# A decoder layer on eight cores: `w_in` kept by blocks, `w_up` staged from the seventh slot on, and the MLP's waits, banks and last rows set anew

### What is the reference?

```python
hn = (_rmsnorm(x, g_pre1) * (1.0 + sc1) + sh1).astype(dt)
z = jnp.einsum('bld,de->ble', hn, w_in).astype(f32)       # q, k, v, o, gates, u
h, C1, n1, m1 = _mlstm_sequence(qh, kh, vh, logf, igh, C0, n0, m0)
h = _rmsnorm(h, g_head) * jax.nn.sigmoid(heads(o))
p_out, buf1 = _pool_mixer(u, buf, pos0, w_pool, pool_scale)
mix = jnp.einsum('blm,md->bld', jnp.concatenate([h, p_out], -1), w_out)
x = x + ga1 * _rmsnorm(mix, g_post1)

hn2 = (_rmsnorm(x, g_pre2) * (1.0 + sc2) + sh2).astype(dt)
f = jnp.square(jax.nn.relu(jnp.einsum('bld,df->blf', hn2, w_up)))
f = jnp.einsum('blf,fd->bld', f, w_down)
x = x + ga2 * _rmsnorm(f, g_post2)
```

### What was edited?

It has two halves.

The mixer's half: `w_in` is kept as five blocks [block, k, column] in place of one row of 2560 columns, so that each block of `w_up` has the place of one block of `w_in` and waits for that block's last user alone. The first two blocks of `w_up` are staged and cast in the seventh slot; the last adaLN piece goes one slot earlier. All casts of `w_up` and `w_down` are POOL's now (ACT had a part of them). In the last slot `up` of MLP tile 0 starts ahead of the output projections, has 8 groups in place of 6, and stands between the other steps; the samples' readout is done behind it; `n` is transposed on PE and stored as four rows in place of a transposing store of single elements.

The MLP's half: the `down` sum starts once the first 23 rows of `f` blocks are there and waits for the others inside the sum; from tile 2 on `up` has banks 0 to 3 and `down` 4 to 7; the transpose of tile 2's rows stands inside the last `down` block of tiles 0 and 1; the last 128 rows are normed, added and stored in two halves of 512 columns.

```diff
-    w_in_t = sb("w_in_t", [128, 8, 2560], BF16); w_out_t = sb("w_out_t", [128, 8, D], BF16)
+    w_in_t = sb("w_in_t", [128, 5, 8, 512], BF16); w_out_t = sb("w_out_t", [128, 8, D], BF16)
...
+UPHOME = (2, 3, 0, 1, 4)
+UPFREE = (("v", 7, 1), ("o", 7, 1), ("qk", 7, 1), ("qk", 7, 3), ("u", 7, 1))
-UP7 = 12
+UP7 = 16
...
-    wup = [sb(f"wup{b}", [128, 8, 512], BF16, over=base + b * 8192) for b in range(5)]
+    wup = [sb(f"wup{b}", [128, 8, 512], BF16, over=base + UPHOME[b] * 8192) for b in range(5)]
...
         if blk < 5:
-            e.wait_ge(*at("full", "u", 7, 1))
+            e.wait_ge(*at("full", *UPFREE[blk]))
...
     def tensor_program(e):
...
-        readout(7, 0)
-        wo(6, 0)
-        hT_T(9)
-        readout(7, 1)
-        s_mix()
         for kk in range(2):
             e.wait_ge(*at("read", "hT", 8, kk))
         e.wait_ge(*at("upc", 0, 0)); e.wait_ge(*at("upc", 0, 1))
-        up(0, 0, T); up(0, 2, T)
+        up(0, 0, T)
+        wo(6, 0)
+        readout(7, 0)
+        up(0, 2, T)
+        e.wait_ge(*at("upc", 1, 0)); e.wait_ge(*at("upc", 1, 1))
+        up(0, 4, T)
+        readout(7, 1)
         wo(6, 1)
+        hT_T(9)
         hh(7, 0)
-        e.wait_ge(*at("upc", 1, 0)); e.wait_ge(*at("upc", 1, 1))
-        up(0, 4, T); up(0, 6, T)
+        up(0, 6, T)
         hh(7, 1)
-        s_wo()
+        last_n()
         e.wait_ge(*at("upc", 2, 0)); e.wait_ge(*at("upc", 2, 1))
         up(0, 8, T)
+        up(0, 10, T)
+        s_mix()
         wo(7, 0)
+        s_wo()
+        e.wait_ge(*at("upc", 3, 0)); e.wait_ge(*at("upc", 3, 1))
+        up(0, 12, T)
         s_sum(1)
-        up(0, 10, T)
         wo(7, 1)
+        up(0, 14, T)
...
             if blk == 2:
+                s_hT(1)
+            if blk == 4:
                 spread(5)
-            if blk == 3:
-                s_hT(1)
-        for t in range(2):
-            e.wait_ge(*at("f", t, 30))
...
                     for k in range(32):
+                        if cb == 0 and j == 0 and (k == 0 or k >= 24) and k % 2 == 0:
+                            e.wait_ge(*at("f", t, k or 22))
...
+                    if cb == 3 and t == 1 and j == 0:
+                        hT_T(10)
-        hT_T(10)
...
-            e.wait_ge(*at("f", t, 31 if t == TS else 30))
...
-                pv = take(e, "dn", t, j, n=2)
+                pv = take(e, "dn", t, j, n=2, b=4 + 2 * j)
                 for half in range(2):
                     for k in range(32):
+                        if t != TS and j == 0 and half == 0 and (k == 0 or k >= 24) and k % 2 == 0:
+                            e.wait_ge(*at("f", t, k or 22))
...
     def gpsimd_program(e):
...
+            if i == 6:
+                cast_up(0, 0); cast_up(0, 1)
+            if i:
                 residual("wo", i - 1, 0)
             history(i)
+            if i == 6:
+                cast_up(1, 0); cast_up(1, 1)
...
-            cast_down(cb, 0); cast_down(cb, 2)
+            for q in range(4):
+                cast_down(cb, q)
...
     def sync_program(e):
...
-            if 1 <= i < 7:
+            if 1 <= i < 6:
                 ada_piece(*late[2 * i - 1][1:])
+            if i == 6:
+                up_piece(0, 0); up_piece(0, 1)
...
+            if i == 5:
+                ada_piece(*late[11][1:])
+            if i == 6:
+                up_piece(1, 0); up_piece(1, 1)
...
-        up_piece(0, 0); up_piece(0, 1); up_piece(1, 0)
+        up_piece(2, 0); up_piece(2, 1)
...
-        e.dma_start(out=n_p.rearrange("h d -> d h"), in_=Cst[:, :, 128]).then_inc(*dsig("o_n", "o_n"))
+        e.wait_ge(*at("read", "nT"))
+        e.dma_start(out=n_p[:, :], in_=kws[0:4, :]).then_inc(*dsig("o_n", "o_n"))
```

### What did one profiled run look like?

The page is one execution under the profiler, slowest core; times in us unless marked ns, Lnnn a source line. Parts: engine busy times, 40 slices in busy tenths (PEclk is TensorE's granted clock), DMA queues, the critical chain, the costliest instruction groups (busy, mean ns, idle before and its releaser), DMA issues.

```text
span 950.3 us, 17797 instructions; the slowest of 8 cores (929.3 to 950.3 us)
## 1 busy us (share of the span) xinstructions
PE 790.7 (83%) x6210; PEld 538.7 (57%) x6210; DVE 383.9 (40%) x720; ACT 382.5 (40%) x785; POOL 213.6 (22%) x193
## 2 busy tenths in 40 slices
PE   0565778988999997838499989999899998998995
PEld 0333454645646755526387877567476583674852
DVE  0141653574465476722341025233343363442511
ACT  2154554756576676422553134234123232141311
POOL 3101280424245244623222030020000000000001
PEclk9877997999999999878699999999999999999998
DMA  8988946759567576677999333001022040120201
GB/s 211 294 257 229 305 137 213 246 98 167 204 211 250 174 235 236 211 141 232 307 290 293 119 109 115 1 25 69 22 78 78 23 136 21 56 79 22 68 1 45
DMA packets 83854, 142.80 MB, mean 150 GB/s; under 512 B 7510, under 2 KB 51222, under 8 KB 82726
## 3 DMA queue, kind: packets, MB, share of 16 engines
q1 hardware_dynamic: 83766, 141.65, 48.9%
HBM read 120.17 MB, written 21.92 MB: 150 GB/s over the span
## 4 chain that ended last, share of the span: by engine, by line
PE 64%; DMA 12%; DVE 6%; issue 5%; ACT 5%; SPq 4%; POOL 2%; another core or an unknown queue 0%; POOLq 0%; DVEq 0%; ACTq 0%
PE ps L577 20%; PE ps L663 18%; PE ps L300 7%; PE ps L637 6%; DMA stg<-w_up 5%; PE ps L306 4%; DMA stg<-w_ada 3%; PE ps L363 3%; DMA stg<-w_out 1%; PE ps L375 1%; ACT junk L682 1%; DVE ftmp L1097 1%; DVE fT L1319 1%; SPq L1667 1%; SPq L1582 1%
## 5 line engine op out<-in xcount | busy, mean ns | idle before, releaser
L663 PE MATMUL ps<-wdn,fT 128*128 128x512 bf16 x768 | 170.9, 384 | 16.4 <-DVE fT L1319 9.3
L663 PEld LDWEIGHTS ps<-wdn,fT 128*128 128x128 bf16 x768 | 75.3, 99 | 110.1 <-issue 23.7
L577 PE MATMUL ps<-hT,wup 128*128 128x256 bf16 (+1 forms) x1024 | 123.5, 284 | 16.8 <-ACT GA L839 8.7
L679 ACT ACTIVATE rl<-ps 128x512 f32<-128x512 f32 (+1 forms) x144 | 79.4, 555 | 125.6 <-PE ps L577 94.4
L1097 DVE SCALAR_TENSOR_TENSOR ftmp<-ps,stat,GA 128x1024 f32<-128x1024 f32 x32 | 41.0, 1282 | 217.3 <-ACT stat L726 217.2
L1440 POOL TENSOR_TENSOR stg<-stg,ftmp 128x1024 f32<-128x1024 f32 x16 | 37.9, 2368 | 388.0 <-DVE ftmp L1097 388.0
L1319 DVE TENSOR_TENSOR fT<-rl 128x512 bf16<-128x512 f32 x112 | 86.3, 786 | 95.6 <-ACT rl L679 95.6
L577 PEld LDWEIGHTS ps<-hT,wup 128*128 128x128 bf16 x1024 | 102.4, 101 | 36.2 <-issue 17.8
L577 PE MATMUL ps<-hTb,wup 128*128 128x256 bf16 x1024 | 116.6, 277 | 0.0
L577 PEld LDWEIGHTS ps<-hTb,wup 128*128 128x128 bf16 x1024 | 101.8, 99 | 14.2
L682 ACT ACTIVATE junk<-ps 128x1024 bf16<-128x1024 f32 x32 | 32.7, 1021 | 186.6 <-PE ps L663 143.2
(11 more groups left out here) (240 smaller groups left out, 906.3 us busy)
## 6 DMA issues: line engine op xcount, KB each, us to landing
stg<-w_ada SPq DMA_DIRECT2D x24, 1024.0 KB, 10.3
stg<-w_up SPq DMA_DIRECT2D x16, 1024.0 KB, 8.8
stg<-w_down SPq DMA_DIRECT2D x16, 1024.0 KB, 7.7
stg<-w_in SPq DMA_DIRECT2D x10, 1024.0 KB, 13.9
xn<-x_p SPq DMA_DIRECT2D x16, 512.0 KB, 7.5
mub<-muscr SPq DMA_DIRECT2D x16, 512.0 KB, 5.7
xq<-x_p SPq DMA_DIRECT2D x16, 512.0 KB, 7.9
x1scr<-xq SPq DMA_DIRECT2D x16, 512.0 KB, 4.7
```

Source lines behind the costliest of these rows:

```text
L577: ins = e.matmul(bk[:, h * T:h * T + n], lhsT=wup[(m + h) // 4][:, k, (m + h) % 4 * 128:((m + h) % 4 + 1) * 128], rhs=hTm(t)[:, k, 0:n], s ...
L663: ins = e.matmul(pv[:, half * 512:(half + 1) * 512], lhsT=fT[0][:, k, j * 128:(j + 1) * 128], rhs=wdn[:, k, half * 512:(half + 1) * 512], ...
L679: e.activation(out=out, in_=src, func=func, **kws_).then_inc(*sig("act", "read", *group))
```

### How fast was the old version?

| | before |
|---|---|
| median of 3 runs | 952.66 us |
| the profiled execution's own time | 951.83 us |
| span of its slowest core (core 0) | 950.3 us |
| spans of the eight cores | 929.3 to 950.3 us |
| PE busy | 790.7 us, 83% of the span |
| DVE, ACT, POOL busy | 383.9, 382.5, 213.6 us |
| mean granted TensorE clock | 0.94 |
| DMA | 142.80 MB, mean 150 GB/s |

### What was expected?

PE sets the end but is starved from about 362 to 474 us, and the bound stays DMA. Terms 28 + 9.3 + 7.1 + 4.2 + 3.4 + 4 = 56 us take 953 to 897 us, range 880 to 922.

### What happened to the run time?

Run time went down by 6.4%.

The changed kernel takes 893.91 us (median of 4 runs, 891.3 to 894.67) against 956.13 us for the kernel before, run beside it: a ratio of 0.9361, with a 95% interval of 0.9301 to 0.9422.

The account below looks back on a forecast made before the run.

Parts of the forecast that it names:

- The mixer's term, 28 us: Starved stretch before the first `down`: two blocks staged in the seventh slot, `up` groups filling holes; about 28 of 32 idle us.
- The bound stays DMA: Same stretch: w_down has to follow w_up, so about 28 us credited, not all idle time and lost clock.
- POOL takes ACT's casts; it has the room: Casts of w_up and w_down: POOL can carry ACT's share; no gain of its own in the sum.
- The MLP's terms: In the MLP: gains of 9.3, 7.1, 4.2 and 3.4 us, plus 4 for the first `down` and last rows.
- The waits for the last squares before `down`: In the MLP, before `down`: PE waits 9.3 us for the last squares, which the change takes off its path.
- a bank still being read: In the MLP: PE waits 7.1 us for such a bank, which the change takes off its path.
- 4.2 us for tile 2's transposed rows: In the MLP: PE's wait for these rows, 4.2 us, which the change takes off its path.
- The part for slower matmuls behind a bank wait: In the MLP: 64 matmuls after each bank wait took 15.66 us against 13.97; two such pairs give back 3.4 us.
- The 2 us for the first `down`: At the first `down`: a saving of about 2 us.
- The last rows by halves: At the kernel's end: handling the last rows in halves saves about 2 us.
- The strongest way to the other side: Seventh-slot casts delay POOL, weights stay late: first half loses some 10 us; about 935 us, or 955; no separate chance given.

### Why was the prediction right in the time and wrong in a cause?

**The measured outcome.** The time fell by 6.4% in two halves that add: the MLP's half alone gave 3.2% (0.9684), the mixer's alone 2.5% (0.9745). The main cause in the mixer's half is that ScalarE no longer casts pieces of w_up and w_down: with those casts moved to GpSimd and nothing else changed, the kernel took 0.9761 of the time before (0.9696 to 0.9827). TensorE was then no longer held by ScalarE's work that stood behind the casts, and the first `down` matmul followed the last cast of w_up by 15.9 us in place of 37.8. In the MLP's half it is that TensorE's waits between the groups are gone: from tile 3's start to TensorE's last matmul 285.1 us in place of 306.0, and 285.3 with that half alone (each on the slowest core of its trace).

**The total.** 897 us were predicted, 893.9 measured, and the range and the direction held.

**The mixer's term, 28 us: the size right, the cause wrong.** The trace gave 29.4 us to the first `down`, of which 2.3 belong to a wait for squares that the MLP's half removed: 27. But the prediction read the idle time as w_up arriving late for want of DMA time, credited the two blocks staged in the seventh slot with taking 4 MB (13 us) out of the last slot, and let `up` groups fill the rest; the long chains of VectorE and ScalarE, which it named too, had no term. The step that failed is that one. The 28 us were a credit out of 32 us of idle time, not added up along a path, so that they fit is luck. With the staging in the seventh slot taken back and all else kept, the kernel took 0.9397 of before (0.9332 to 0.9461), the changed one 0.9361: no difference that can be told. The last cast of w_up did begin earlier in the changed kernel, at 436.0 us (median of the cores) against 456.2, but at 435.8 without the early blocks too. With the early staging but the old orders of TensorE, ScalarE and VectorE the gain was 0.9678, so the new order of the last slot was not the cause either. "The bound stays DMA" failed too: in the hole that was left (390 to 420 us) DMA's share was 0.72, then 0.49, and TensorE's waits there were for ScalarE and VectorE (9.3, 3.5 and 2.7 us); from 441.7 us on, where the share was 0.98, TensorE was busy 33.33 of 33.35 us.

**"POOL takes ACT's casts; it has the room": counted as nothing, worth most of it.** The question asked was whether GpSimd could carry the work. The one that mattered was what stood behind those casts in ScalarE's program. ScalarE stood at five pieces of w_up that had not come, 36.5 us in all. At the longest of these stands, 13.8 us, the row sums of the last output projection were behind the cast; VectorE then waited 16.8 us for ScalarE and TensorE 15.0 us for a bank. Behind the last of these casts stood a copy that frees a bank, and TensorE waited 8.7 us for it. The Trainium skill, "Perfetto Trace Analysis", in its part on the tensor engine's instructions, calls ScalarE, VectorE and GpSimd strict first in, first out; the trace agrees, as no instruction of ScalarE passed the cast in those 13.8 us. Putting the pieces earlier in the DMA queue helped little: with only the orders round w_up changed the last cast of w_up began at 446.8 us against 456.2 (medians of the cores), but the ratio was 0.9925, and ScalarE stood 19.7 us at a later cast. Nor did the gain come from earlier pieces: with the casts alone moved, the DMA queue stood 27.1 us at stores that wait for residuals (25.8 before), and the last cast of w_up began at 454.8 us against 456.2. Which of the moved casts, those of w_up or of w_down, carry the gain was not isolated; the stands above are all at w_up.

**The MLP's terms.** The waits for the last squares before `down` (9.3 us) and for a bank still being read (7.1 us) went as predicted, and so did 4.2 us for tile 2's transposed rows; none of them is left in the waits of TensorE. The part for slower matmuls behind a bank wait, 3.4 us, was near in size: two groups of 64 matmuls at 15.66 us became 13.8, and with the banks alone put back 2.0 us of it came back beside 7.0 of wait. But the prediction read it as following each bank wait, and took 13.97 us (from 868.14 us) as the time without one. That group stands itself right behind the third bank wait; second groups of a tile without such a wait took 13.81 and 13.83 us. So the slow matmuls followed two of the three waits, where the granted clock was 0.95 and 0.97 in the stretches around them, and not the third, where it was 1.00. The 2 us for the first `down` were one wait of 2.3 us and some 1.8 us of matmuls that had run slow behind it (the longest 421 ns, after the change 273). The last rows by halves gave 1.2 us (10.1 to 8.9 us behind the last matmul), not 2. Together some 31 us against 28.

**The strongest way to the other side**, that the casts of the seventh slot hold up GpSimd and that GpSimd alone keeps the weights as late as before (935 us), was real in its first half, but small and hidden by the gain. The casts of the seventh slot held GpSimd, so its first scaled q of tile 7 began at 370.0 us in place of 359.8, its window sums ended at 379.5 in place of 373.8, and casts then ran beside VectorE's pooling. The readout's second half, which TensorE now reaches behind three `up` groups, waited 9.3 us. With the seventh slot's staging taken back this wait was 0.8 us, and TensorE waited 5.2 us for the first block instead; that the early blocks gave back here what they gained is the likeliest reason why they brought nothing, but it was not isolated. Its 935 us did not come. In the changed kernel w_up was not as late as before (its last cast at 436.0 us against 456.2); and with the casts alone moved, where w_up was as late as before (454.8), the kernel still gained 2.4%.

### What carries over to other kernels?

Where an engine in a chain of small steps also does bulk work that waits for a DMA, read from its timeline what stands behind that wait, not only how busy it is: here ScalarE was 40% busy, and giving its casts away was worth 2.4% because of stands of 36.5 us in all with other engines' inputs behind them. A ring in the trace (here a late piece, ScalarE, VectorE, GpSimd's residual, its store, and the next piece behind that store in the DMA queue) is a lead and not a price: with ScalarE taken out of it the transfers here came no earlier, and the gain lay elsewhere. A gain forecast from "less is loaded here" needs a test of its own: the same total came from another line of the same diff.

### What did the runs show of the hardware that was not expected?

Operations of VectorE with two SBUF inputs took several times longer here while GpSimd cast. The four poolings of tile 7 (128x256, both inputs in SBUF), whose median over the kernel is 0.42 us, took 2.0 to 2.6 us each in the changed kernel, some 8.6 us together, beside casts and a residual of GpSimd; these are rows of VectorE and of GpSimd, with start us, us, line, operation, idle before:

```profile
379.59 2.00 DVE L1211 SCALAR_TENSOR_TENSOR mixT<-ptA,uext 128x256 bf16<-128x256 f32 x1 [1.20 <-POOL ptB L1501]
381.52 2.10 DVE L1211 SCALAR_TENSOR_TENSOR mixT<-ptB,uext 128x256 bf16<-128x256 f32 x1
383.54 2.57 DVE L1211 SCALAR_TENSOR_TENSOR mixT<-ptA,uext 128x256 bf16<-128x256 f32 x1
386.03 2.10 DVE L1211 SCALAR_TENSOR_TENSOR mixT<-ptB,uext 128x256 bf16<-128x256 f32 x1
```

```profile
379.43 3.92 POOL L1529 CAST wup<-stg 128x2048 bf16<-128x2048 f32 x2
383.31 2.51 POOL L1478 TENSOR_TENSOR xq<-xq,ftmp 128x1024 f32<-128x1024 f32 x1
385.78 2.08 POOL L1529 CAST wup<-stg 128x2048 bf16<-128x2048 f32 x1
```

Each pooling ends about when a GpSimd instruction ends (the last three at 383.6, 386.1 and 388.1 us, against 383.4, 385.8 and 387.9), as if it had to wait for its turn; that it waits so is read from these times and not tested. An operation that reads PSUM beside GpSimd did not stretch: `ftmp` at 377.11 us took 1.28 us beside the window sums. With the seventh slot's staging taken back three of the four poolings were at 0.41 us and one at 1.61. The Trainium skill, "GPSIMD Engine Reference", section 1, says that GpSimd's SBUF interfaces are shared with VectorE and contended by VectorE's instructions with two SBUF inputs; the trace agrees, and gives the size: about 7 us on the path here. How much of the 9.3 us wait of the readout is this and how much the later window sums was not taken apart.
